# Second FFN's up projection with seven block products in place of eight (Strassen's form), its gated tiles kept in device memory

## What was changed

The product of the activations with one pair of column tiles (gate tile i, value tile i) is taken as a 2 x 2 by 2 x 2 block product: even and odd row tiles of the weights against the first and second half of the sequence. It is made from seven block products in the form of Strassen and Winograd. The sums of activation blocks (t1 to t4) are made once on VectorE from blocks scaled on ScalarE. The sums of weight blocks are made on GpSimd for every pair, four of 128 x 512, beside seven low parts; the weights go through a ring of four slots. The seven products go to three half banks, with copies of intermediate values on ScalarE and the additions on VectorE; two sets of banks alternate. The activations now fill the memory where the gated tiles stood, so each gated tile (128 x 1024) is stored to device memory and fetched again for the down projection, which runs after all of the up projection in groups of 8, 6 and 8 tiles. The first products of the pair at the join are ordered by the blocks that are ready. The semaphores of the first stage are cleared and used again.

```diff
--- before.py
+++ after.py
...
+    BLOCKS = ("b11", "t2", "t1", "b21", "t3", "b22", "t4")
+    early_at = {"b11": 0, "t2": 2, "t1": 4, "b21": 6, "t3": 8, "b22": 10, "t4": 12}
+    late_at = {"b11": 0, "t2": 2, "t1": 8, "b22": 10, "b21": 4, "t3": 6, "t4": 12}
+    q_sum, q_hi, q_lo, q_used, q_snap, q_evac, q_conv = (
+        sem("q_" + n) for n in "sum hi lo used snap evac conv".split())
...
+        def sum_blocks(self, dve, j, t):
+            if t == "t1":
+                self.after_scale(dve, j, "b12")
+                a, b = (j, "b12"), (j, "b11")
+            elif t == "t2":
+                self.after_scale(dve, j, "b22")
+                self.after_sum(dve, j, "t1")
+                a, b = (j, "b22"), (j, "t1")
+            elif t == "t3":
+                a, b = (j, "b22"), (j, "b12")
+            else:
+                self.after_scale(dve, j, "b21")
+                self.after_sum(dve, j, "t2")
+                a, b = (j, "b21"), (j, "t2")
+            nc.vector.tensor_tensor(self.f32(j, t), self.f32(*a), self.f32(*b), ALU.subtract).then_inc(x_sum, 1)
...
+        def cast_act(self, act, j, b):
+            if b == "all":
+                self.after_sum(act, j, "t4")
+                nc.scalar.copy(self.early[:, :, 0, j, :], self.early32[:, :, 1, j, :]).then_inc(x_cast, 1)
+                return
+            last = 3 if j == 4 else j
+            if b[0] == "t":
+                self.after_sum(act, last, b)
+                if j == 4:
+                    self.after_sum(act, 2, b)
+            else:
+                self.after_scale(act, last, b)
+                if j == 4:
+                    self.after_scale(act, 2, b)
+            nc.scalar.copy(self.piece(self.x_hi, j, b), self.f32(j, b)).then_inc(x_cast, 1)
+        def rest_dve(self, dve, j, b):
+            self.after_cast(dve, j, b)
+            if b == "all":
+                nc.vector.tensor_tensor(self.early[:, :, 1, j, :], self.early32[:, :, 1, j, :],
+                                        self.early[:, :, 0, j, :].bitcast(F32), ALU.subtract).then_inc(x_rest, 1)
+                return
+            if b in ("b21", "b22"):
+                self.after_sum(dve, 3, "t4" if b == "b21" else "t3")
+            nc.vector.tensor_tensor(self.piece(self.x_lo, j, b), self.f32(j, b), self.piece(self.x_hi, j, b).bitcast(F32),
+                                    ALU.subtract).then_inc(x_rest, 1)
...
+        def w_hi_act(self, act, n):
+            i, k = n // SEVEN, n % SEVEN
+            if i == NP:
+                return
+            if k in (0, 3, 6):
+                self.wait_raw(act, i, ("11", "12", "22")[k // 3])
+            else:
+                act.wait_ge(q_sum, 4 * i + {1: 2, 2: 1, 4: 3, 5: 4}[k])
+            if n > 3:
+                act.wait_ge(q_used, n - 3)
+            nc.scalar.copy(self.ring[n % 4][:, 0, :, :], self.source(i, k)).then_inc(q_hi, 1)
+        def w_lo_pool(self, pool, n):
+            i, k = n // SEVEN, n % SEVEN
+            pool.wait_ge(q_hi, n + 1)
+            pool.tensor_tensor(self.ring[n % 4][:, 1, :, :], self.source(i, k), self.ring[n % 4][:, 0, :, :].bitcast(F32),
+                               op=ALU.subtract).then_inc(q_lo, 1)
+        def pair_pool(self, pool, i):
+            n = SEVEN * i
+            s1, s2 = self.sums[:, 0, :, :], self.sums[:, 1, :, :]
+            self.w_lo_pool(pool, n)
+            self.wait_raw(pool, i, "21")
+            self.wait_raw(pool, i, "22")
+            pool.tensor_tensor(s1, self.raw["21"], self.raw[self.raw22(i)], op=ALU.add).then_inc(q_sum, 1)
+            pool.wait_ge(q_sum, 4 * i + 1)
+            pool.tensor_tensor(s2, s1, self.raw["11"], op=ALU.subtract).then_inc(q_sum, 1)
+            self.w_lo_pool(pool, n + 1)
+            pool.tensor_tensor(self.raw["21"], self.raw["11"], self.raw["21"], op=ALU.subtract).then_inc(q_sum, 1)
+            self.w_lo_pool(pool, n + 2)
+            self.w_lo_pool(pool, n + 3)
+            pool.tensor_tensor(s2, self.raw["12"], s2, op=ALU.subtract).then_inc(q_sum, 1)
+            self.w_lo_pool(pool, n + 4)
+            self.w_lo_pool(pool, n + 5)
+            self.w_lo_pool(pool, n + 6)
...
+        def part_pe(self, pe, i, k, first=0, end=KC):
+            n = SEVEN * i + k
+            bank = self.banks[i % 2][(0, 1, 2, 0, 1, 2, 1)[k]]
+            b = BLOCKS[k]
+            w = self.ring[n % 4]
+            if first == 0:
+                pe.wait_ge(q_lo, n + 1)
+                if k < 3 and i > 1:
+                    pe.wait_ge(q_evac, 6 * (i - 2) + (2, 6, 6)[k])
+                elif k in (3, 4, 5):
+                    pe.wait_ge(q_snap, 3 * i + k - 2)
+                elif k == 6:
+                    pe.wait_ge(q_evac, 6 * i + 3)
+            for j in range(first, end):
+                for part, x in ((0, self.x_hi), (0, self.x_lo), (1, self.x_hi)):
+                    last = nc.tensor.matmul(bank, w[:, part, j, :], x[b, j // 2][:, j % 2, :],
+                                            start=k < 3 and j == 0 and part == 0 and x is self.x_hi,
+                                            stop=j == KC - 1 and part == 1, skip_group_check=True)
+            if end == KC:
+                last.then_inc(q_used, 1)
+        def first_pair_pe(self, pe):
+            for k in range(3):
+                self.after_rest(pe, 1, "all")
+                self.part_pe(pe, 0, k, 0, 2)
+                self.after_rest(pe, 2, BLOCKS[k])
+                self.part_pe(pe, 0, k, 2, 3)
+            for k in range(3):
+                self.after_rest(pe, 3, BLOCKS[k])
+                self.part_pe(pe, 0, k, 3, 4)
+            self.after_rest(pe, 4, "b21")
+            self.part_pe(pe, 0, 3)
+            self.nm.sums_pe(pe)
+            self.after_rest(pe, 4, "t3")
+            self.part_pe(pe, 0, 4)
+            self.nm.wide_pe(pe)
+            self.after_rest(pe, 4, "b22")
+            self.part_pe(pe, 0, 5)
+            self.after_rest(pe, 4, "t4")
+            self.part_pe(pe, 0, 6)
+        def products_pe(self, pe):
+            self.first_pair_pe(pe)
+            pe.wait_ge(ln_kept, self.nm.late + 1)
+            pe.wait_ge(unit_free, self.free_units)
+            for i in range(1, NP):
+                for k in range(SEVEN):
+                    self.part_pe(pe, i, k)
+            pe.wait_ge(q_evac, 6 * (NP - 2) + 6)
+            for g, (first, n_all) in enumerate(self.groups):
+                down = self.down_unit(g)
+                for pair, k, n in self.pair_chunks(g):
+                    for s in range(2):
+                        if k == 0:
+                            pe.wait_ge(unit_free, down + s + 1)
+                        pe.wait_ge(w_lo_done, pair * 2 + (s + 3))
+                        for t in range(n):
+                            pe.wait_ge(f_lo, self.made + first + k + t + 2)
+                            last = self.down_tile(pe, g, s, k + t, s, t)
+                        last.then_inc(w_used, 1)
+                for c in range(2, DT):
+                    pe.wait_ge(unit_free, down + c + 1)
+                    for chunk, (k, n) in enumerate(self.dn.chunks(n_all)):
+                        pe.wait_ge(w_lo_done, (down + c) * 2 + (chunk + 3))
+                        for t in range(n):
+                            last = self.down_tile(pe, g, c % 2, k + t, chunk, t)
+                        last.then_inc(w_used, 1)
+                    if g == len(self.groups) - 1:
+                        if c == 2:
+                            self.after.turn_pe(pe, 0)
+                        self.after.turn_pe(pe, c - 1)
...
+        def hidden_sp(self, sp, m):
+            sp.wait_ge(f_h, self.made + m + 2)
+            sp.dma_start(d_hidden[m, :, :], val[:, :]).then_inc(h_out, 16)
+        def fetch_sp(self, sp, m):
+            place = self.h_at[m]
+            sp.wait_ge(h_out, 16 * (m + 1))
+            if m >= 4:
+                sp.wait_ge(h_in[m % 4], 16 * (m // 4))
+            if m < 14:
+                sp.wait_ge(q_used, SEVEN * (NP - 1) + place // 2 + 1)
+            else:
+                self.dn.wait_unit(sp, self.down_unit(1) - 1, 1)
+            sp.dma_start(self.c_f32[place][:, :], d_hidden[m, :, :]).then_inc(h_in[m % 4], 16)
...
+        def load_sp(self, sp):
+            for i in range(1, NP):
+                for n in ("22", "11", "12", "21") if i > 1 else ("11", "12", "21", "22"):
+                    self.load_raw(sp, i, n)
+                if i > 1:
+                    self.hidden_sp(sp, i - 2)
+            self.load_chunk(sp, 0, 0)
+            for m in range(8):
+                self.fetch_sp(sp, m)
+                if m == 2:
+                    self.load_chunk(sp, 0, 1)
+            self.hidden_sp(sp, NP - 2)
+            self.hidden_sp(sp, NP - 1)
+            for g in range(len(self.groups)):
+                if g:
+                    self.load_chunk(sp, g, 0)
+                    self.load_chunk(sp, g, 1)
+                for c in range(2, DT):
+                    self.load_down(sp, g, c)
```

(176 more changed lines are left out.)

272 lines of the change are left out of this document (267 added, 5 removed).

## The computation

```python
def rms_norm(x, g):
    y = x * lax.rsqrt(jnp.mean(x * x, axis=-1, keepdims=True) + NORM_EPS)
    return y * g

def conv_ffn(xn, w_up, conv_w, conv_b, w_down):      # xn: 1 x 1024 x 1024, w_up: 1024 x 5632
    h = causal_dwconv(xn @ w_up, conv_w, conv_b)     # three taps along the sequence
    gate, val = jnp.split(h, 2, axis=-1)             # 2816 columns each
    return (jax.nn.silu(gate) * val) @ w_down        # w_down: 2816 x 1024

def reference(x, ...):
    for i in range(2):
        ...                                          # layer 0: RWKV-7 and RG-LRU; layer 1: S5, GELU, GLU
        x = x + conv_ffn(rms_norm(x, f_norm_g[i]), f_w_up[i], f_conv_w[i], f_conv_b[i], f_w_down[i])
    return rms_norm(x, final_norm_g)
```

## The kernel as it stood

| | before |
|---|---|
| time, median of three runs | 2648.54 us (2648.53 to 2649.72) |
| span of the profiled execution | 2648.6 us |
| TensorE matmuls, busy | 2570.1 us (97%), x13389 |
| VectorE busy | 1298.5 us (49%) |
| ScalarE busy | 920.6 us (35%) |
| GpSimd busy | 889.7 us (34%) |
| HBM read, written | 130.04 MB, 29.36 MB |

### Profiler output for the unedited kernel

How to read it: one execution, slowest core, us unless ns; L and a number is a source line. 1 busy time by engine, 2 the same in 40 slices (tenths; PEclk the granted TensorE clock), 3 DMA queues, 4 the chain that set the end, 5 groups by cost and what they waited for, 6 DMA issues and landing times.

```text
span 2648.6 us, 35162 instructions
## 1 busy us (share of the span) xinstructions
PE 2570.1 (97%) x13389; PEld 2145.3 (81%) x13389; DVE 1298.5 (49%) x1682; ACT 920.6 (35%) x1432; POOL 889.7 (34%) x812
## 2 busy tenths in 40 slices
PE   8999899999999999999999999999999999999997
PEld 6788788887788878888888889878788888888886
DVE  5441578786445465655654446723344314431443
ACT  5443345453333213343433343322233213321333
POOL 5322444543222236665642211112222222222221
PEclk8999999999999999999999999999999999999998
DMA  3111000000122112342331136511111111111112
GB/s 104 48 48 48 17 1 1 1 1 13 47 61 56 44 48 72 111 137 67 130 116 48 48 134 197 186 52 48 44 48 48 48 48 48 48 52 48 48 44 88
DMA packets 240249, 165.18 MB, mean 62 GB/s; under 512 B 24037, under 2 KB 227335, under 8 KB 238087
## 3 DMA queue, kind: packets, MB, share of 16 engines
q1 hardware_dynamic: 225927, 141.88, 17.9%
q10 hardware_dynamic: 14208, 21.76, 2.3%
HBM read 130.04 MB, written 29.36 MB: 60 GB/s over the span
## 4 chain that ended last, share of the span: by engine, by line
PE 66%; issue 5%; DVE 2%; POOL 2%; ACT 1%; SPq 0%; DMA 0%; POOLq 0%; DVEq 0%; ACTq 0%
PE acc_o L1705 55%; PE acc_o L1954 4%; PE bank_a L2966 1%; POOL dense_lo L197 1%; PE bank_b L2989 1%; PE acc_o L2254 1%; PE bank_b L2610 1%; PE bank_b L2615 1%; PE bank_a L2601 1%; DVE val L2187 0%; PE bank_b L2978 0%; PE bank_b L2979 0%; PE bank_b L2977 0%; POOL t_gx L2533 0%; POOL t_mg L2526 0%
## 5 line engine op out<-in xcount | busy, mean ns | idle before, releaser
L197 POOL TENSOR_TENSOR dense_lo<-dense_raw,dense_hi 128x512 fp32r<-128x512 f32 (+2 forms) x318 | 422.4, 1329 | 1174.7 <-ACT dense_hi L190 1173.3
L190 ACT CAST dense_hi<-dense_raw 128x512 fp32r<-128x512 f32 (+2 forms) x318 | 188.6, 594 | 740.2 <-PE acc_o L1705 689.3
L1705 PE MATMUL acc_o<-a_hi,dense_hi 128*128 128x512 f32 x1304 | 405.9, 392 | 5.6 <-POOL dense_lo L197 3.4
L1705 PE MATMUL acc_o<-a_lo,dense_hi 128*128 128x512 f32 x1304 | 403.0, 390 | 0.0
L1705 PE MATMUL acc_o<-a_hi,dense_lo 128*128 128x512 f32 x1304 | 402.6, 390 | 0.0
L1705 PE MATMUL acc_o<-c_hi,dense_hi 128*128 128x512 f32 x1064 | 329.5, 391 | 4.7 <-POOL dense_lo L197 4.7
L1705 PE MATMUL acc_o<-c_lo,dense_hi 128*128 128x512 f32 x1064 | 328.1, 389 | 0.0
L1705 PE MATMUL acc_o<-c_hi,dense_lo 128*128 128x512 f32 x1064 | 327.7, 389 | 0.0
L1705 PEld LDWEIGHTS acc_o<-a_hi,dense_hi 128*128 128x128 f32 x1304 | 242.8, 188 | 57.8 <-issue 3.6
L1705 PEld LDWEIGHTS acc_o<-a_hi,dense_lo 128*128 128x128 f32 x1304 | 245.6, 188 | 51.5
L1705 PEld LDWEIGHTS acc_o<-a_lo,dense_hi 128*128 128x128 f32 x1304 | 245.4, 188 | 51.6
(11 more groups left out here) (455 smaller groups left out, 3786.1 us busy)
## 6 DMA issues: line engine op xcount, KB each, us to landing
dense_raw<-in_f_w_up SPq DMA_DIRECT2D x176, 256.0 KB, 3.0
dense_raw<-in_f_w_down SPq DMA_DIRECT2D x72, 256.0 KB, 2.8
w_raw_e<-in_e_w_in SPq DMA_DIRECT2D x42, 256.0 KB, 3.0
s_states<-t_hx ACTq DMA_DIRECT2D x16, 512.0 KB, 3.0
g_in<-s_inputs SPq DMA_DIRECT2D x8, 1024.0 KB, 5.0
hx<-s_states SPq DMA_DIRECT2D x8, 1024.0 KB, 5.0
dense_raw<-in_o_w_glu SPq DMA_DIRECT2D x32, 256.0 KB, 2.8
s_inputs<-t_in ACTq DMA_DIRECT2D x14, 512.0 KB, 2.7
```

The costliest lines, as they stand in the source:

```text
L190: nc.scalar.copy(self.hi[:, par, 0:n, :], self.raw[:, par, 0:n, :]).then_inc(w_hi_done, 1)
L197: pool.tensor_tensor(self.lo[:, par, 0:n, :], self.raw[:, par, 0:n, :], self.hi[:, par, 0:n, :].bitcast(F32), op=ALU.subtract).then_inc(w_ ...
L1705: last = nc.tensor.matmul(acc[:, h * HALF:(h + 1) * HALF], w[:, chunk, j, :], x[:, k + j, h * HALF:(h + 1) * HALF], start=first, stop=final)
```

## Expected

The second FFN was taken as bound by TensorE, busy 661.54 of 664.00 us. The sum was 2648.5 - 59.9 for removed matmuls + 4 to 6 at the join = about 2594 us, range 2586 to 2610 us.

## On the chip

About level: a run takes 0.23% less time than it did.

The kernel with the change takes 2642.38 us, median of 14 runs (2636.4 to 2647.91), against 2648.53 us before: a ratio of 0.9977 (95% interval 0.9969 to 0.9985), or some 6 us. The forecast was 2594 us. The medians differ by 6 us only: the profiled execution after was one of the faster ones, and 3.4 us of its lead lie ahead of the stages that the change touches.

The account below looks back on a forecast made before the run.

Parts of the forecast that it names:

- Removed matmuls: Up projection: 84 matmuls a tile in place of 96, 264 fewer over 22 tiles, 59.9 us less at 0.227 us each.
- GpSimd at 1.445 us an operation, 15.9 us a tile, and VectorE at some 10 us a tile, both ahead of TensorE: Up projection tiles: eleven GpSimd operations and VectorE's taps, product and evacuations stay under TensorE's 19.1 us a tile.
- The slower kernel named as the strongest other way: Up projection: GpSimd becomes the bound at 2.05 us an operation, 22.6 us a tile, 2666 us in all; chance of slower 0.05.
- No wait for the trip through device memory: Gated tiles go out and come back while TensorE has other tiles to multiply, so no wait was expected.
- About 6 us of idle time at the join, 4 us more than before: Join: first tile's blocks wait on VectorE's sums and remainders behind the last residual add; TensorE's wait before was 2.36 us.

## Looking back

### Why the prediction was wrong

The forecast was 2594 us: 59.9 us less for 264 matmuls, 4 to 6 us more at the join (from the last GLU product to the first product of the second tile), nothing elsewhere. The kernel took 2642.4 us. **The main cause is that four fifths of the matmul time saved was given back in TensorE's waits for the helping engines, and in the lower clock behind these waits, in four places: 9.0 us in the GLU stage, 11.5 us more than forecast at the join, 13.5 us over the other 21 tiles, and 14.2 us in the down projection, 48 us together in the profiled execution.** No single place explains it. The largest cause that two runs isolate is that VectorE and GpSimd hold each other up where both read on-chip memory, worth 13.5 us in the tiles.

- **Removed matmuls: right.** The count fell by 264. With the weight sums left out, and again with the taps cut to 8 columns, TensorE was busy throughout and a tile took 19.04 us, 84 x 0.2267, against 21.76 us before.
- **GpSimd at 1.445 us an operation, 15.9 us a tile, and VectorE at some 10 us a tile, both ahead of TensorE: mis-sized, and this step failed.** GpSimd took 1.70 us an operation, 18.7 us a tile, plus 0.7 us of waiting for ScalarE's cast; VectorE was busy 15.7 us a tile; and a tile took 19.68 us. The 1.445 us had been read where VectorE was busy less than half of the time, with the taps' first input in the accumulator, and was a mean over operations of 1.29 us and of 1.94 us, the latter behind a VectorE subtraction with both inputs in on-chip memory. The change moves the taps' input to on-chip memory and takes GpSimd from four operations a tile to eleven. Taps went from 1.28 us to 2.2 to 2.4 us, and GpSimd's operations took between 1.29 us and 2.27 us, by what ran beside them. With the taps cut, GpSimd's eleven operations fell to 1.36 us, its share from 96% to 80%, and the kernel took 2630.95 us. With the four weight sums left out it took 2632.65 us. TensorE's own waits in the tiles were for a VectorE evacuation behind the slow taps; putting it ahead of the last tap only turned them into waits for GpSimd, and gave 19.62 us a tile. The slower kernel named as the strongest other way, GpSimd as the bound at 2.05 us, had the right mechanism for the tiles; its price was too high.
- **No wait for the trip through device memory: wrong.** The down projection took 260.4 us in place of 246.2 us. A store queued behind five fetches held ScalarE, and with it the next weights, for a wait of 3.7 us; fetches queued behind weights delayed the residual adds, 3.9 us; and TensorE ran for a while below its full clock: the 24 matmuls after the first of these waits took 7.35 us in place of 5.44 us. With only the order of the transfers changed the stretch took 252.8 us and the kernel 2634.26 us. The rest, with 3.8 us of wait still at the turn, stays open.
- **About 6 us of idle time at the join, 4 us more than before: mis-sized.** The join and the first tile took 42.7 us, 12.8 us more than before, where 1.3 us more was forecast. TensorE waited 12.2 us in place of 2.4 us. VectorE's block operations took 1.7 us and not 0.7 us each where GpSimd ran beside them. Clock was lost too: where TensorE had idled 3.4 us its granted clock was 0.57 in the mean from 1908 to 1915 us, mostly the lower level of 1.2 GHz, and where it had idled 4.2 us 0.66 from 1932 to 1942 us. By the mean clocks of the stretch (0.84 over 42.7 us, 0.94 over 29.9 us before) up to an estimated 5 us of the 12.8 us went to the clock. With three of VectorE's operations moved ahead of the last GLU product the join took 40.3 us: their place in the queue had 2.4 us. How the other 9 us divide between slow operations, the clock and the length of the row was not isolated.
- **The GLU stage was left out of the sum altogether.** The change puts two casts of 128x3584, 3.2 us each, ahead of the next weights there, and two iterations of eight took 26.2 us in place of 21.8 us. With them and their remainders on VectorE moved into ScalarE's idle time, 7.9 of the 9.0 us came back and the kernel took 2631.79 us.

In their own stretches four of the edits (short taps, the order of the transfers, the casts moved, the block operations moved) gave 13.5, 7.6, 7.9 and 2.4 us, 31 of the 48 us. They were not tried together, and the short taps leave most of the convolution out, so they show a cause and are no cure; some 17 us, most of them at the join and in the down projection, have no run that gives them back.

For VectorE and GpSimd the Trainium skill, in "SBUF — State Buffer", section "Who interferes with whom", says that a VectorE instruction with two inputs in on-chip memory contends with a GpSimd instruction that reads it, and one with at most one such input, outside VectorE's two-port modes, does not. The trace agrees: additions that read an accumulator took 0.68 us while GpSimd was busy 96% of the time, and taps that read two on-chip tensors took 2.2 to 2.4 us for 1.28 us.

The Trainium skill, in "SBUF — State Buffer", section "SBUF: two separate sides", says that of two such instructions the one that starts first keeps the shared ports for its whole length and that the other is blocked. On who is held up the trace agrees: with the weight sums left out, each of the 16 taps that began just ahead of a low part took 1.28 us, and that low part 2.35 us (2.05 us once). By that rule a tile would need the sum of both, an estimate of 11 x 1.29 + 4 x 1.28 + 1.23 + 1.23 = 21.8 us from times measured where nothing held them up. The measured 19.68 us is less, so here a part of the two did overlap.

### What to carry to other kernels

When a change takes work from the bounding engine and gives it to two others, add up their new times as measured beside each other, and look at where each one's inputs lie: moving an input from the accumulator to on-chip memory nearly doubled the time of an operation whose shape stayed the same (1.28 us to 2.2 to 2.4 us). Look at the spread behind a mean: here the clash stood in the kernel before already, as eight operations of 1.94 us among twenty-one of 1.29 us. Walk the queue of every helping engine at each seam (the stage in front, the join, the turn to the next stage), since here one cast of 3.2 us ahead of the next weights, with its remainder behind it, cost 4.4 us. A wait that is taken away from one engine shows only whose wait comes next; the slack behind it has to be read too.

### What was not expected of the hardware

- VectorE and GpSimd slow each other by about 1 us an operation where they met: a 128x512 subtraction of VectorE went from 0.69 to 1.7 us, a tap from 1.28 to 2.38 us, GpSimd's 128x512 from 1.29 to 2.27 us. The one that starts first can keep its time: a tap that began 0.08 us ahead of GpSimd's operation took 1.28 us, and that operation 2.35 us.
- A wait of TensorE costs more than its length. The GLU stage lost 9.0 us with two new waits of 2.5 us; the granted clock was 0.50 from 1798.4 to 1801.7 us, behind the first of them. And the 24 matmuls after the wait of 3.7 us took 7.35 us in place of 5.44 us.
